# Query heads padded with zeros to 128 rows in the scores of two attention mixers

## The edit

The query tiles of A and D get one slot of 128 rows for each head instead of one for each pair. A head's 64 rows are copied in, and GpSimd sets the other 64 rows to zero, anew in each layer. A score matmul then contracts over all 128 rows of the key tile, of which the zeros silence the other head, and the heads come one after the other. In A the copy of the queries becomes four copies of 64 rows for each pair of heads instead of two of 128. In D a pair is now the two query heads of one key head, so the sink and value slices follow, and the rows of the output weights need no new order: one DMA for each of those units instead of three. TensorE waits for the zeros ahead of the A and D loop.

```diff
--- before.py
+++ after.py
@@ -272,12 +272,12 @@
     pr_c = at("pr_c", T0, [P, 2, 2, NT * P])
     pt_c = at("pt_c", T0 + 2560, [P, 2, 2, NT * P])
 
-    a_q = at("a_q", A0, [P, 2, NTOK])
+    a_q = at("a_q", A0, [P, 4, NTOK])
     a_k = at("a_k", A0 + 2560, [P, 2, NTOK + PAST])
     a_v = at("a_v", A0 + 4096, [P, NCB, 2, 256])
     a_vx = at("a_vx", A0 + 6144, [P, 2, 256])
     a_bias = at("a_bias", A0 + 6656, [P, 8, 4, 48])
-    d_q = at("d_q", A0 + 8192, [P, 2, NTOK])
+    d_q = at("d_q", A0 + 8192, [P, 4, NTOK])
     d_k = at("d_k", A0 + 10752, [P, NTOK + PAST])
     d_v = at("d_v", A0 + 11520, [P, NT + 1, P])
     T1 = A0 + 12288
@@ -326,7 +326,7 @@
         out_st0, out_st1, out_ckv = sem("out_st0"), sem("out_st1"), sem("out_ckv")
         out_y = sem("out_y")
 
-        consts_set = sem("consts_set")
+        consts_set, pads_set = sem("consts_set"), sem("pads_set")
         pool_chain = sem("pool_chain")
         dv_ready = sem("dv_ready")
 
@@ -385,7 +385,7 @@
 
         def dma_count(n):
 
-            return 16 * sum({"up": 2, "wo": 3}.get(units[m][1], 1) for m in range(n % 2, n + 1, 2))
+            return 16 * (n // 2 + 1 + sum(units[m][1] == "up" for m in range(n % 2, n + 1, 2)))
 
         def wait_unit_done(eng, n):
 
@@ -575,14 +575,7 @@
                     return
                 if kind == "wo":
                     src = a["w_out"][l, :, UW * u[2]:UW * u[2] + UW]
-                    dst = dst.rearrange("p (k c) -> p k c", k=KC)
-                    sp.dma_start(dst[:, 0:6, :], src[0:768].rearrange("(k p) c -> p k c", p=P)).then_inc(w_dma[n % 2], 16)
-                    for h in range(2):
-                        r = 768 + P * h
-                        sp.dma_start(dst[HD * h:HD * h + HD, 6:8, :], src[r:r + P].rearrange("(k p) c -> p k c", p=HD))\
-                          .then_inc(w_dma[n % 2], 16)
-                    return
-                if kind == "w1":
+                elif kind == "w1":
                     c = 512 * u[2] + UW * u[3]
                     src = a["mlp_w1"][l, :, c:c + UW]
                 else:
@@ -762,6 +755,13 @@
                 normalise(l, "C")
 
 
+                pool.wait_ge(pv_done, pair_at[(l, "C", 3, 1)] + 1)
+                do(pool.memset(a_q[64:128, 0:4:2, :], 0.0))
+                do(pool.memset(a_q[0:64, 1:4:2, :], 0.0))
+                pool.wait_ge(st_normed, norm_at(l, "swq") + 1)
+                do(pool.memset(d_q[64:128, 0:2, :], 0.0))
+                do(pool.memset(d_q[0:64, 2:4, :], 0.0), pads_set)
+
                 pool.wait_ge(p_read, proj_at[(l, "swkv", NT - 1)] + 1)
                 do(pool.tensor_copy(d_v[:, 0:NT, :], st[:, 0, :, 128:256]), dv_ready)
 
@@ -885,15 +885,17 @@
                 elif n == "naq":
 
                     v = trans_view(i, NTOK)
-                    copy(a_q[:, part, 0:CTX], v[:, 0:CTX])
-                    copy(a_q[:, part, CTX:NTOK].rearrange("p (b r c) -> p r b c", b=NCB, r=ROWS),
-                         v[:, CTX:NTOK].rearrange("p (r b c) -> p r b c", r=ROWS, b=NCB), t_act)
+                    for h in range(2):
+                        r = 64 * h
+                        copy(a_q[r:r + 64, 2 * part + h, 0:CTX], v[r:r + 64, 0:CTX])
+                        copy(a_q[r:r + 64, 2 * part + h, CTX:NTOK].rearrange("p (b r c) -> p r b c", b=NCB, r=ROWS),
+                             v[r:r + 64, CTX:NTOK].rearrange("p (r b c) -> p r b c", r=ROWS, b=NCB), t_act if h else None)
                 elif n == "swq":
 
                     v = trans_view(i, NTOK)
                     r = 64 * part
-                    copy(d_q[r:r + 64, 0, :], v[0:64])
-                    copy(d_q[r:r + 64, 1, :], v[64:128], t_act)
+                    copy(d_q[r:r + 64, 2 * part, :], v[0:64])
+                    copy(d_q[r:r + 64, 2 * part + 1, :], v[64:128], t_act)
                 elif n == "nak":
                     copy(a_k[:, part, :], trans_view(i, NTOK + PAST), t_act)
                 else:
@@ -1276,7 +1278,7 @@
                         do(V.tensor_scalar(nb[:, i % 2, :], mx[:, i % 2, :], -SCALE, None, ALU.mult), max_ready)
                     else:
 
-                        sink = gains[:, GAIN_AT["swa_sink"] + hp:GAIN_AT["swa_sink"] + 4:2]
+                        sink = gains[:, GAIN_AT["swa_sink"] + 2 * hp:GAIN_AT["swa_sink"] + 2 * hp + 2]
                         do(V.scalar_tensor_tensor(mx[:, i % 2, :], mx[:, i % 2, :], SCALE, sink, ALU.mult, ALU.max))
                         do(V.tensor_scalar(nb[:, i % 2, :], mx[:, i % 2, :], -1.0, None, ALU.mult))
                         do(V.tensor_tensor(sink_e[:, i % 2, :], sink, mx[:, i % 2, :], ALU.subtract), max_ready)
@@ -1572,37 +1574,36 @@
                     if kind != "C" and i - 2 >= todo[0][0]:
                         pe.wait_ge(exp_done, signals(i - 2))
                     out = scores(i, pair)
-                    q = slice(0, P) if b is None else slice(CTX + P * b, CTX + P * b + P)
-                    if kind == "C":
-                        for h in range(2):
-                            if i > todo[0][0]:
-                                pe.wait_ge(exp_done, signals(i - 1, h))
-                            head = 2 * hp + h
+                    for h in range(2):
+                        if kind == "C" and i > todo[0][0]:
+                            pe.wait_ge(exp_done, signals(i - 1, h))
+                        head = 2 * hp + h
+                        q = slice(0, P) if b is None else slice(CTX + P * b, CTX + P * b + P)
+                        if kind == "C":
                             keys = [(0, c_k[0:QK, head, 0:P])] if b is None else \
                                 [(0, c_k[0:QK, head, CTX:CTX + 512]), (512, c_k[0:QK, head, CTX + 512:CTX + 640])]
-                            for c, rhs in keys:
-                                last = M.matmul(out[:, h, c:c + int(np.prod(rhs.shape[1:]))], c_q[0:QK, head, q], rhs,
-                                                start=True, stop=True, skip_group_check=True)
-                            last.then_inc(scored, 1)
-                        return
-                    q_t, k_t = (a_q[:, hp, q], a_k[:, hp, :]) if kind == "A" else (d_q[:, hp, q], d_k[:, :])
-                    keys = [(0, k_t[:, 0:P])]
-                    if b is not None and kind == "A":
-                        s = KEY_START[b]
-                        keys = [(0, k_t[:, CTX:NTOK].rearrange("p (r c) -> p r c", r=ROWS)[:, :, s:s + KCOLS]),
-                                (256, k_t[:, NTOK:NTOK + PAST])]
-                    elif b is not None:
-                        s, e = CTX + P * max(b - 1, 0), CTX + P * min(b + 2, 4)
-                        keys = [(0, k_t[:, s:e]), (e - s, k_t[:, NTOK:NTOK + PAST])]
-                    for c, rhs in keys:
-                        width = int(np.prod(rhs.shape[1:]))
-                        for h in range(2):
-                            r = slice(HD * h, HD * h + HD)
+                            lhs = c_q[0:QK, head, q]
+                        elif kind == "A":
+                            lhs = a_q[:, head, q]
+                            keys = [(0, a_k[:, hp, 0:P])]
+                            if b is not None:
+                                s = KEY_START[b]
+                                loc = a_k[:, hp, CTX:NTOK].rearrange("p (r c) -> p r c", r=ROWS)[:, :, s:s + KCOLS]
+                                keys = [(0, loc), (256, a_k[:, hp, NTOK:NTOK + PAST])]
+                        else:
+                            lhs = d_q[:, head, q]
+                            keys = [(0, d_k[:, 0:P])]
+                            if b is not None:
+                                s, e = CTX + P * max(b - 1, 0), CTX + P * min(b + 2, 4)
+                                keys = [(0, d_k[:, s:e]), (e - s, d_k[:, NTOK:NTOK + PAST])]
+                        for n, (c, rhs) in enumerate(keys):
+                            width = int(np.prod(rhs.shape[1:]))
                             dst = out[:, h, c:c + width]
                             if len(rhs.shape) == 3:
                                 dst = dst.rearrange("p (r c) -> p r c", r=ROWS)
-                            last = M.matmul(dst, q_t[r], rhs[r], start=True, stop=True, skip_group_check=True)
-                    last.then_inc(scored, 1)
+                            last = M.matmul(dst, lhs, rhs, start=True, stop=True, skip_group_check=True)
+                        if h or kind == "C":
+                            last.then_inc(scored, 1)
 
                 def turn(i, pair):
 
@@ -1631,7 +1632,7 @@
                             elif kind == "A":
                                 v = a_vx[:, 0, d] if b is None else a_vx[:, 1, d] if j == 2 else a_v[:, b, j, d]
                             else:
-                                d = slice(HD * h, HD * h + HD)
+                                d = slice(HD * hp, HD * hp + HD)
                                 v = d_v[:, 0, d] if b is None else d_v[:, NT, d] if j == n - 1 \
```

(1 more changed line is left out.)

## The program it belongs to

```python
def rms_norm(x, g): ...
def project_mixers(h, p):            # h @ w_in, split; q and k RMS-normed per head
    ...
def neighbourhood_attention(q, k, v, ctx_k, ctx_v, rpb):     # mixer A, latent tokens
    ...
    s_loc = jnp.einsum('brcqhd,brckhd->brchqk', qg, kb).astype(jnp.float32) * scale + bias
    s_loc = jnp.where(mask[None, None, :, None, :, :], s_loc, NEG)
    s_ctx = jnp.einsum('brcqhd,blhd->brchql', qg, ctx_k).astype(jnp.float32) * scale
    p = jax.nn.softmax(jnp.concatenate([s_loc, s_ctx], axis=-1), axis=-1).astype(v.dtype)
    ...
def window_attention(q, k, v, ctx_k, ctx_v, sink):           # mixer D, 4 query heads on 2 key heads
    ...
    qb = q.reshape(b, nb, SWA_BLOCK, SWA_KV_HEADS, g, d)
    s_loc = jnp.einsum('bnqhgd,bnjhd->bnhgqj', qb, kb).astype(jnp.float32) * scale
    s_loc = jnp.where(valid[None, :, None, None, :, :], s_loc, NEG)
    s_ctx = jnp.einsum('bnqhgd,blhd->bnhgql', qb, ctx_k).astype(jnp.float32) * scale
    p = jax.nn.softmax(jnp.concatenate([s_loc, s_ctx, s_sink], axis=-1), axis=-1).astype(v.dtype)
    ...
def latent_layer(x, mod, cache, rows, cols, p):              # context_layer is alike, without cache
    h = rms_norm(x, p['norm1']) * (1 + sc1) + sh1
    (na_q, na_k, na_v), pool_in, mla_q, ckv, kpe, (sq, sk, sv) = project_mixers(h, p)
    o_na = neighbourhood_attention(na_q, na_k, na_v, c_na_k, c_na_v, p['na_rpb'])
    o_pool = multiscale_pool(pool_in, p['pool_w'], p['pool_scale'])
    ...
    o_mla = dense_attention(q, jnp.concatenate([mk, ck], axis=1), jnp.concatenate([mv, cv], axis=1))
    o_swa = window_attention(axial_rope(sq, rows, cols), axial_rope(sk, rows, cols), sv, c_swa_k, c_swa_v, p['swa_sink'])
    mixed = jnp.concatenate([o_na, o_pool, o_mla, o_swa], axis=-1)
    x = x + g1 * (mixed @ p['w_out'])
    return channel_mlp(x, sh2, sc2, g2, p)                   # squared-ReLU MLP, 1024 -> 4096 -> 1024
```

## The kernel as it stood

| | |
|---|---|
| time, median of 3 runs | 1801.42 us (1798.92 to 1802.59) |
| profiled execution, its own time | 1802.59 us |
| its span in the profile | 1800.7 us |
| TensorE matmuls (PE) busy | 1627.4 us, 90% of the span |
| TensorE weight loads (PEld) busy | 1496.8 us, 83% |
| VectorE (DVE) busy | 899.8 us, 50% |
| ScalarE (ACT) busy | 645.5 us, 36% |
| GpSimd (POOL) busy | 160.9 us, 9% |
| chain that ended last | PE 75%, DVE 14%, ACT 6%, issue 2%, POOL 1%, DMA 1% |

### Its profile

One profiled execution on the slowest core, in us unless ns is written; L12 is line 12 of the kernel. 1 busy time (PEld: TensorE's weight loads), 2 busy tenths in 40 slices (PEclk: granted clock), 3 DMA queues, 4 the chain that ended last, 5 costly groups with the idle time before them and its releaser, 6 DMA issues.

```text
span 1800.7 us, 28085 instructions
## 1 busy us (share of the span) xinstructions
PE 1627.4 (90%) x11686; PEld 1496.8 (83%) x11686; DVE 899.8 (50%) x1358; ACT 645.5 (36%) x987; POOL 160.9 (9%) x115
## 2 busy tenths in 40 slices
PE   5778897889899999999968799977969999999998
PEld 3755795578899999999948569946959999999998
DVE  3553336844644445444574533486473454444543
ACT  4444533742522212222153554356343222222221
POOL 1002202520100000000010030053010000000000
PEclk8787998999999999999979899989989999999999
DMA  9440343325222322222234005341212222222221
GB/s 314 143 142 1 54 135 107 118 88 159 83 71 72 93 71 71 71 71 94 73 123 143 24 1 114 106 148 48 71 29 90 71 71 71 80 85 71 71 71 59
DMA packets 150854, 160.91 MB, mean 89 GB/s; under 512 B 16390, under 2 KB 132808, under 8 KB 150728
## 3 DMA queue, kind: packets, MB, share of 16 engines
q1 hardware_dynamic: 150024, 158.92, 28.8%
q10 hardware_dynamic: 576, 0.16, 0.0%
q0 software_dynamic: 128, 0.05, 0.0%
HBM read 154.20 MB, written 4.65 MB: 88 GB/s over the span
## 4 chain that ended last, share of the span: by engine, by line
PE 75%; DVE 14%; ACT 6%; issue 2%; POOL 1%; DMA 1%; ACTq 0%; DVEq 0%; SPq 0%; POOLq 0%
PE ps L1489 56%; PE ps L1561 11%; PE ps L1584 2%; PE ps L1615 1%; PE ps L1469 1%; DVE hf L1176 1%; DVE extrema L1274 1%; PE ps L1637 1%; POOL pr_a L749 1%; ACT pt_c L786 1%; DVE rstd L1151 1%; DVE extrema L1257 1%; DVE mod L1130 1%; PE ps L1604 1%; DVE w_lo L1117 1%
## 5 line engine op out<-in xcount | busy, mean ns | idle before, releaser
L1489 PE MATMUL ps<-h_hi,w_hi 128*128 128x320 f32 x1280 | 295.1, 312 | 18.4 <-DVE h_lo L1168 14.6
L1316 DVE SCALAR_TENSOR_TENSOR xT<-ps,mod,xT 128x128 f32<-128x128 f32 (+2 forms) x432 | 190.1, 440 | 237.2 <-PE ps L1489 225.8
L786 ACT ACTIVATE w_hi<-w_raw 128x2048 fp32r<-128x2048 f32 (+1 forms) x90 | 171.1, 1901 | 366.9 <-PE ps L1489 357.5
L1489 PE MATMUL ps<-h_lo,w_hi 128*128 128x320 f32 x1280 | 293.5, 311 | 0.0
L1489 PE MATMUL ps<-h_hi,w_lo 128*128 128x320 f32 x1280 | 293.1, 310 | 0.0
L1117 DVE TENSOR_TENSOR w_lo<-w_raw,w_hi 128x2048 fp32r<-128x2048 f32 (+1 forms) x90 | 204.7, 2275 | 135.5 <-ACT w_hi L786 134.3
L1489 PE MATMUL ps<-z_hi,w_hi 128*128 128x320 f32 x1024 | 233.8, 309 | 0.9 <-DVE xT L1316 0.9
L1489 PE MATMUL ps<-z_lo,w_hi 128*128 128x320 f32 x1024 | 233.2, 309 | 0.0
L1489 PE MATMUL ps<-z_hi,w_lo 128*128 128x320 f32 x1024 | 233.2, 309 | 0.0
L1489 PEld LDWEIGHTS ps<-h_hi,w_hi 128*128 128x128 f32 x1280 | 215.1, 189 | 21.6 <-issue 13.0
L1489 PEld LDWEIGHTS ps<-h_lo,w_hi 128*128 128x128 f32 x1280 | 215.9, 189 | 0.0
(11 more groups left out here) (216 smaller groups left out, 1888.0 us busy)
## 6 DMA issues: line engine op xcount, KB each, us to landing
w_raw<-in_mlp_w SPq DMA_DIRECT2D x64, 1024.0 KB, 5.3
ada_own<-in_w_ada SPq DMA_DIRECT2D x53, 512.0 KB, 4.7
w_raw<-in_w_in SPq DMA_DIRECT2D x16, 1024.0 KB, 6.6
ada_mix<-in_w_ada SPq DMA_DIRECT2D x21, 512.0 KB, 7.4
ada_room<-in_w_ada SPq DMA_DIRECT2D x16, 512.0 KB, 8.8
w_raw<-in_w_out SPq DMA_DIRECT2D x8, 768.0 KB, 5.2
ada_first<-in_w_ada SPq DMA_DIRECT2D x6, 512.0 KB, 9.0
x_in<-in_x_sample SPq DMA_DIRECT2D x1, 2048.0 KB, 8.6
```

Of the source, the lines that this page charges most:

```text
L786: do(nc.scalar.activation(out, in_, ACT.Copy), sem)
L1316: do(V.scalar_tensor_tensor(dst, src, gate[:, m:m + 1], dst, ALU.mult, ALU.add), sem if last else None)
L1489: ins = M.matmul(out[:, a_, :], lhs, rhs[:, HALF * a_:HALF * a_ + HALF], start=first and n == 0, stop=last and n == 2)
```

## On the chip

New time over old: 1.0058, so slower.

The changed kernel takes 1807.06 us (median; 1806.32 to 1817.28) against 1798.92 us for the kernel before in the same comparison (1791.96 to 1802.59): a ratio of 1.0058, interval 1.0042 to 1.0076, so 10.4 us slower (7.6 to 13.7). The profiled execution of the changed kernel took 1817.28 us, the longest of those nine runs, so its stages are read one by one and its span is not set beside the median.

What follows compares the result with a forecast made beforehand. TensorE was taken as nearly full in the A and D loops, idling only for GpSimd's scaled probabilities. Exposed scores of 16 us plus 3 us for copies made 19 us, giving 1820 us, range 1809 to 1829.

Steps and rivals of the forecast that it cites:

- The price of a block: In mixers A and D, scores over 128 rows: 0.65 us more per 768-column block, 0.85 per 1024, 24 us for both layers.
- What shows of it: In the A and D loops, idle waits absorb part of the 24 us; two thirds taken as exposed, 16 us.
- reading of A: In A's loop, TensorE idles only 0.60 to 1.03 us before every second turn, for GpSimd's scaled probabilities; D up to 1.74.
- the scores feed the steps behind them: In the A and D loops, a pair's scores feed maximum, exponential and scaling that release the turn two steps later.
- The copies: A's query copies on ScalarE, twice as many, delay the next projection bank by up to 1.85 us a layer; 3 us in all.
- Zeros and DMAs: Zeroing runs while GpSimd is free and the merged weight DMAs are not waited for: nothing for either.
- The base of the sum: For the whole kernel, 19 us added to a median of 1801.42 us, giving 1820 us.
- the faster side: In the A and D loops, GpSimd waits absorb the scores and TensorE keeps its clock: about 1797 us; chance of faster 0.05.

## Afterwards

### Why the direction was right and the size too large

**The main cause.** The change makes the score matmuls of mixers A and D take about 1.7 times as long on TensorE (0.92 to 1.57 us for a block of 768 columns), because two heads on 64 rows each ran side by side and two heads on 128 rows do not. With the change's tiles, copies and zeros, but scores on halves, D's pairs and the DMAs as before, the kernel took 0.2 us more than before (-2.5 to 2.9). The same kernel with each of those scores issued twice, and nothing else, took 13.7 us more (9.9 to 17.4). The changed kernel, compared on the same chip as the latter, took 14.9 us more (11.1 to 18.7), in the first comparison 10.4 us (7.6 to 13.7).

**The price of a block: right.** The forecast was 0.65 us more for a block of 768 columns and 0.85 for one of 1024. The blocks went from 0.92 to 1.57 us and from 1.14 to 2.00 us, and TensorE's busy time rose by 24.3 us, against 24 forecast, at mean granted clocks of 0.952 before and 0.950 after. The Trainium skill, in "TensorE: Matmul & The Clock Gate", under "Why this matters for your kernels", says that a matmul over 32 rows takes as long as one over 128 and that the gain is in tiles running at the same time. The trace agrees for 64 rows: 768 columns on halves issued twice took 1.58 us, on 128 rows once 1.57 us.

**What shows of it: the step that failed.** The forecast called TensorE nearly full in the loops of A and D and let two thirds of the 24 us show, 16 us, without adding up the idle times. About half showed, 12 us. The two loops grew from 79.1 and 78.3 us to 87.9 and 81.4 us, 11.9 us together, and by length times granted clock (about the length at 2.4 GHz throughout) from 75.9 and 75.2 to 81.7 and 81.4 us, 12.0 us.

The rest filled idle time, which was 14.4 and 15.4 us of the loops before and 9.4 and 10.0 us after. Most of that is the waits for GpSimd's scaled probabilities: 11.7 and 12.2 us before, 8.4 and 8.0 us after. Waits for DMAs that bring the weights of the loop's other work went from 3.7 to 0.8 us in both loops together. The forecast's reading of A, a wait at every second pair, was about right. That of D, up to 1.74 us, was too low: the first layer has waits of 2.90 and 2.12 us there. Only a part of the idle time was filled, which fits the forecast's remark that the scores feed the steps behind them: VectorE's waits for scores grew from 3.9 to 20.0 us. When the changed scores were issued twice, the idle time fell to 2.2 us a loop, and of the added 48 us 33 showed by the first comparison and 28 by the later one.

**The copies: right.** The forecast was 3 us for twice as many copies of A's queries on ScalarE. They took 3.67 us instead of 1.85 us a layer, and the stretch from A's query transposes to the first score grew from 81.4 to 82.7 us in both layers: 2.6 us. A time that small was not resolved by the timed runs of the kernel with the change's tiles, copies and zeros alone.

**Zeros and DMAs: nothing seen.** The forecast put both at nothing. In the trace after, the first score of each loop waits for VectorE, as it did before, and not for the zeros. The kernel with D's pairs and three DMAs as before, but the same score time, came to within 1.2 us of the changed one; with intervals of nearly 4 us to either side, a small cost is not excluded.

**The base of the sum.** The forecast added its 19 us to 1801.42 us, the median of three runs. The nine runs of the comparison have a median of 1798.92 us. From 1801.42 us the measured 10.4 us would have ended at about 1812 us, inside the forecast range of 1809 to 1829 us, where 1807.06 us lies below it. Of the 13 us between 1820 and 1807 us, about 2.5 are this base and about 4 the share that shows. The rest is what the first comparison gave less than the stretches add up to.

**The granted clock: left out of the sum.** The stretches add up to 12 + 2.6, about 15 us, which is what the later comparison gave, where both kernels ran at a mean granted clock of 0.955. The first comparison gave 10.4 us. The 28 runs of the changed kernel taken there had a mean clock of 0.957. The one profile of the kernel before had 0.952, and its runs in the later comparisons 0.954 and 0.955. A clock higher by 0.001 to 0.003 is worth 2.5 to 5 us at most (0.0014 and 0.0027 x 1805), so it could fill the gap of 4.5 us at its upper end only. That it did so is not shown, and the intervals of the two comparisons overlap. The forecast knew of the clock, but only as a help to the faster side. There its sum is also loose: twice 1.8 us off 1801.4 is about 1798 us, not 1797, and its own 3 us for the copies are left out.

**What stays open.** With every score of A and D issued twice on halves in the kernel before, and nothing else changed, the mean clock was 0.962 against 0.954 and the time only 3.8 us longer (1.1 to 6.5), while the loops took as long as the changed kernel's. Span times mean clock, run by run, comes to 1730 us for it, to 1713 us for the kernel before, and to 1727 to 1731 us for the changed kernel and for the one with the change's copies and doubled scores. By this measure, which counts all time at 1.2 GHz as lost, the doubled scores cost there what they cost elsewhere, and the higher clock hid it. Why the clock was higher is not known. Nor is it settled how the cost divides between A and D: with A's scores alone back on halves the kernel still took 8.1 us more than before, at 1722 us by the same measure.

### What to carry to other kernels

Float32 matmuls over 64 rows that alternate between the two halves of the array ran side by side here: a block of 768 columns took 0.92 us, and 1.57 us when padded to 128 rows, whatever the padding simplifies elsewhere. Before taking a fixed share of added work as exposed, sum the idle time of the engine over the whole loop (length less busy). That sum, here 15 us a layer, is the most that can absorb. Of the 12 us a layer added here it absorbed about half, since the added work also delayed what the waits were for. When stretches of two traces differ in granted clock, compare length times clock before reading a cause into the length.

### What the runs showed of the hardware that was not expected

Mixer C, with the same TensorE instructions in the kernels read here, took between 78.3 and 84.7 us, at a granted clock of 0.98 and 0.88. That is up to 6 us a layer that go with how much of it TensorE ran at 1.2 GHz, in a stretch without the changed score matmuls, and more than the copies cost. So a difference of a few microseconds in this kernel needs the stage's clock beside it.

ScalarE's copy of 512 elements took up to 592 ns on 64 partitions and up to 598 ns on 128, so splitting a copy by partitions doubled its time.
